# A ring of six input buffers with paced loads, products of ones until data come, residual squares on ScalarE, and one weight load moved ahead

**Trace summary.** How to read it: one execution, slowest core, us unless ns; L and a number is a source line. 1 busy time by engine, 2 the same in 40 slices (tenths; PEclk the granted TensorE clock), 3 DMA queues, 4 the chain that set the end, 5 groups by cost and what they waited for, 6 DMA issues and landing times.

```text
span 418.6 us, 8710 instructions; the slowest of 8 cores (411.8 to 418.6 us)
## 1 busy us (share of the span) xinstructions
PE 395.1 (94%) x3587; PEld 372.3 (89%) x3587; DVE 183.8 (44%) x562; ACT 137.0 (33%) x310; POOL 53.4 (13%) x102
## 2 busy tenths in 40 slices
PE   1999999999999999989998999799999999999896
PEld 1999999999999999867786559699999999999896
DVE  2663223034431113598853631476655656000274
ACT  3655854130020001366542314244333333111141
POOL 1410270030010021082210000110000000000030
PEclk9999999999999999999998989999999999999989
DMA  7889534043353078089999906998898888888301
GB/s 193 243 250 279 167 100 126 13 135 106 108 154 99 2 230 222 2 247 240 333 330 322 323 8 202 317 333 305 276 295 286 284 278 263 279 291 286 137 2 52
DMA packets 29174, 84.97 MB, mean 203 GB/s; under 512 B 3988, under 2 KB 11352, under 8 KB 27728
## 3 DMA queue, kind: packets, MB, share of 16 engines
q1 hardware_dynamic: 27552, 75.10, 56.7%
q0 software_dynamic: 1584, 9.34, 7.5%
HBM read 82.93 MB, written 1.49 MB: 202 GB/s over the span
## 4 chain that ended last, share of the span: by engine, by line
PE 80%; DMA 11%; DVE 5%; ACT 1%; issue 1%; SPq 1%; DVEq 0%; ACTq 0%
PE pp L607 32%; PE pp L956 30%; DMA kw_t<-in_k_win 4%; PE pp L658 4%; DMA w_ple<-in_w_ple 3%; DMA v_c<-in_pool_v,row_ids 3%; DMA w_raw<-in_w_c 2%; PE pp L967 1%; PE pp L774 1%; PE pp L632 1%; PE pp L937 1%; PE pp L748 1%; PE pp L719 1%; DVE x L1702 1%; SPq L430 1%
## 5 line engine op out<-in xcount | busy, mean ns | idle before, releaser
L607 PE MATMUL pp<-w_hi,x_lo 128*128 128x256 f32 (+1 forms) x184 | 51.9, 282 | 0.0
L607 PE MATMUL pp<-w_hi,x_hi 128*128 128x256 f32 (+1 forms) x184 | 51.8, 281 | 0.0
L607 PE MATMUL pp<-w_lo,x_hi 128*128 128x256 f32 (+1 forms) x184 | 51.8, 281 | 0.0
L607 PE MATMUL pp<-x_hi,w_hi 128*128 128x344 f32 (+1 forms) x144 | 46.6, 324 | 0.0
L607 PE MATMUL pp<-x_hi,w_lo 128*128 128x344 f32 (+1 forms) x144 | 46.0, 319 | 0.0
L607 PE MATMUL pp<-x_lo,w_hi 128*128 128x344 f32 (+1 forms) x144 | 45.9, 319 | 0.0
L956 PE MATMUL pp<-xg,table 128*128 128x134 f32 x368 | 43.5, 277 | 0.0
L956 PEld LDWEIGHTS pp<-xg,table 128*128 128x128 f32 x368 | 42.8, 189 | 0.0
L1262 ACT ACTIVATE conv<-up,taps 128x134 f32<-128x134 f32 x44 | 21.7, 498 | 49.3 <-DVE up L1713 49.3
L1126 ACT ACTIVATE probs<-probs,neg_max 128x1024 f32<-128x1024 f32 (+1 forms) x16 | 15.0, 937 | 61.6 <-DVE neg_max L1467 61.6
L607 PEld LDWEIGHTS pp<-w_hi,x_hi 128*128 128x128 f32 x184 | 34.7, 189 | 0.0
(11 more groups left out here) (275 smaller groups left out, 680.9 us busy)
## 6 DMA issues: line engine op xcount, KB each, us to landing
table<-in_w_up SPq DMA_DIRECT2D x22, 512.0 KB, 4.6
tw_l<-in_w_up SPq DMA_DIRECT2D x16, 512.0 KB, 4.9
w_raw<-in_w_kv SPq DMA_DIRECT2D x20, 256.0 KB, 4.8
xn<-in_x_rows SPq DMA_DIRECT2D x8, 512.0 KB, 4.6
table<-forget_rows SPq DMA_DIRECT2D x8, 512.0 KB, 10.4
table<-in_w_down SPq DMA_DIRECT2D x8, 512.0 KB, 4.3
x_raw<-in_x_t SPq DMA_DIRECT2D x7, 514.0 KB, 5.4
table<-in_w_out SPq DMA_DIRECT2D x6, 512.0 KB, 20.9
```

The lines of the kernel that those rows point to most:

```text
L607: ins = nc.tensor.matmul(out, a[p], b[q], start=first and part == 0, stop=last and part == 2)
```

**Timings so far.**

- time, median of 3 runs: 419.41 us (419.38 to 420.02)
- the profiled execution: 420.44 us; span of its slowest core 418.6 us, of all cores 411.8 to 418.6 us
- TensorE (PE) busy: 395.1 us, 94% of the span
- VectorE (DVE), ScalarE (ACT), GpSimd (POOL) busy: 183.8, 137.0, 53.4 us
- the chain that ended last: PE 80%, DMA 11%, DVE 5%, ACT 1%
- DMA: 84.97 MB, mean 203 GB/s

**Computes.**

```
h = rmsnorm(x) @ w_in          # queries, keys, values, forget gates; 1028 rows x 1024, per core
mix = [forgetting attention, 8 heads | dilated window attention, 8 heads]
x1 = x + rmsnorm(mix @ w_out)                       # 134 rows per core from here on
u  = rmsnorm(x1) @ w_up ; hcv = conv_b + width-3 causal convolution of u
x2 = x1 + rmsnorm((gelu(a) * b) @ w_down)           # a, b: the halves of hcv
y  = x2 + sigmoid(rmsnorm(x2) @ w_ple_gate) * (p @ w_ple)
```

**Modification.** It does four things. The two rings of three input buffers become one ring of six in the same memory, used by the slices and then by the rows; SyncE waits for the landing of earlier pieces before it issues later ones, sends the second pair of weight slices ahead of slice 2, and the small constants wait for weight piece 7; `gains` goes by ScalarE's queue. TensorE takes 14 products of a matrix of ones by itself before it waits for the first data, and VectorE, not GpSimd, fills the ones. The squares of the residual are taken on ScalarE, right behind each gain, and not on GpSimd. `w_ple` is issued ahead of tiles 8 to 11.

```diff
+INPUTS = 6
+WARM_UP = 14
-    x_raw = sb(early, "x_raw", [P, 3, TOK], side="right")
-    xn = sb(early, "xn", [P, 3, D_MODEL], side="right")
+    x_in = sb(early, "x_in", [P, INPUTS, TOK], side="right")
+    x_raw = lambda k: x_in[:, k % INPUTS, :]
+    x_row = lambda t: x_in[:ROWS[t], (KT + t) % INPUTS, 0:D_MODEL]
...
             def load_x(k):
-                if k >= 3:
-                    sp.wait_ge(sem("x_lo_ready"), k - 2)
-                    sp.wait_ge(sem("x_own_ready"), k - 2)
-                sp.dma_start(x_raw[:, k % 3, :], d["x_t"][k]).then_inc(sem(f"x_loaded{k % 3}"), 16)
+                if k >= INPUTS:
+                    sp.wait_ge(sem("x_lo_ready"), k - INPUTS + 1)
+                    sp.wait_ge(sem("x_own_ready"), k - INPUTS + 1)
+                sp.dma_start(x_raw(k), d["x_t"][k]).then_inc(sem(input_loaded(k)[0]), 16)
...
-            sp.dma_start(gains[:, :, :], d["gains"]).then_inc(sem("gains_loaded"), 16)
-            sp.dma_start(x_raw[:, 0, 0:HEAD_COLS], d["x_t"][0][:, 0:HEAD_COLS]).then_inc(sem("x_head_loaded"), 16)
+            sp.dma_start(x_raw(0)[:, 0:HEAD_COLS], d["x_t"][0][:, 0:HEAD_COLS]).then_inc(sem("x_head_loaded"), 16)
             load_w(0)
-            sp.dma_start(x_raw[:, 0, HEAD_COLS:], d["x_t"][0][:, HEAD_COLS:]).then_inc(sem("x_loaded0"), 16)
+            sp.dma_start(x_raw(0)[:, HEAD_COLS:], d["x_t"][0][:, HEAD_COLS:]).then_inc(sem(input_loaded(0)[0]), 16)
+            sp.wait_ge(sem("x_head_loaded"), 16)
             load_x(1)
+            load_w(1)
+            wait_input(0)
             load_x(2)
-            load_w(1)
             load_x(3)
+            load_w(2)
+            wait_input(1)
             load_x(4)
-            load_w(2)
+            wait_input(2)
             load_x(5)
+            load_w(3)
+            wait_input(3)
             load_x(6)
-            load_w(3)
             load_x(7)
             for n in range(4, 8):
                 load_w(n)
+            sp.wait_ge(sem("w_loaded3"), 32)
...
             sp.wait_ge(sem("mixed_b"), HEADS)
-            for i in range(8, RING):
-                load_tile(i)
             sp.dma_start(w_ple[:, :, :], d["w_ple"]).then_inc(sem("ple_loaded"), 16)
-            for i in range(RING, len(tiles)):
+            for i in range(8, len(tiles)):
                 load_tile(i)
...
-            for q, x in ((0, x1), (1, x2)):
-                for k in range(KT):
-                    pool.wait_ge(sem("x_ready"), KT * q + k + 1)
-                    if k == 0:
-                        pool.wait_ge(sem("summed"), 1 + 2 * q)
-                    nc.gpsimd.tensor_tensor(square[:, k, :], x[:, k, :], x[:, k, :], ALU.mult)\
-                        .then_inc(sem("pool_squared"), 1)
...
+            pe.wait_ge(sem("ones_ready"), 1)
+            for _ in range(WARM_UP):
+                nc.tensor.matmul(pp[:, 7, 0:P], ones[:, :], ones[:, :], start=True, stop=True)
...
+            act.dma_start(gains[:, :, :], d["gains"]).then_inc(sem("gains_loaded"), 16)
...
                     nc.scalar.activation(xg[:, k, :], x[:, k, :], ACT.Copy, scale=gains[:, row, k:k + 1])\
                         .then_inc(sem("xg_ready"), 1)
+                    nc.scalar.activation(square[:, k, :], x[:, k, :], ACT.Square).then_inc(sem("x_squared"), 1)
...
+            nc.vector.memset(ones[:, :], 1.0).then_inc(sem("ones_ready"), 1)
```

More of the change, by code:

```diff
@@ L244, in build @@
     KEY_JOBS_END = job_at[("K", 5, 2)] + 1
+    x_raw = lambda k: x_in[:, k % INPUTS, :]
+    x_row = lambda t: x_in[:ROWS[t], (KT + t) % INPUTS, 0:D_MODEL]
+    input_loaded = lambda i: (f"input_loaded{i % INPUTS}", 16 * (i // INPUTS + 1))
     def wait_evacuated(eng, n):
@@ L330, in load_x @@
             def load_x(k):
-                if k >= 3:
-                    sp.wait_ge(sem("x_lo_ready"), k - 2)
-                    sp.wait_ge(sem("x_own_ready"), k - 2)
-                sp.dma_start(x_raw[:, k % 3, :], d["x_t"][k]).then_inc(sem(f"x_loaded{k % 3}"), 16)
+                if k >= INPUTS:
+                    sp.wait_ge(sem("x_lo_ready"), k - INPUTS + 1)
+                    sp.wait_ge(sem("x_own_ready"), k - INPUTS + 1)
+                sp.dma_start(x_raw(k), d["x_t"][k]).then_inc(sem(input_loaded(k)[0]), 16)
             def load_rows(t):
[L337 to L340, removed]
+                if t < INPUTS:
+                    sp.wait_ge(sem("x_lo_ready"), KT + t - INPUTS + 1)
+                    sp.wait_ge(sem("x_own_ready"), KT + t - INPUTS + 1)
+                else:
+                    sp.wait_ge(sem("squared"), t - INPUTS + 1)
+                sp.dma_start(x_row(t), d["x_rows"][t * P:t * P + ROWS[t], :]).then_inc(sem(input_loaded(KT + t)[0]), 16)
             def load_w(n):
@@ L347, in load_w, with wait_input @@
                 sp.dma_start(w_raw[:, n % 4, :, 0:V_COLS[min(c, 2)]], src).then_inc(sem(f"w_loaded{n % 4}"), 16)
-            sp.dma_start(gains[:, :, :], d["gains"]).then_inc(sem("gains_loaded"), 16)
-            sp.dma_start(x_raw[:, 0, 0:HEAD_COLS], d["x_t"][0][:, 0:HEAD_COLS]).then_inc(sem("x_head_loaded"), 16)
+            def wait_input(i):
+                sp.wait_ge(sem(input_loaded(i)[0]), input_loaded(i)[1])
+            sp.dma_start(x_raw(0)[:, 0:HEAD_COLS], d["x_t"][0][:, 0:HEAD_COLS]).then_inc(sem("x_head_loaded"), 16)
             load_w(0)
-            sp.dma_start(x_raw[:, 0, HEAD_COLS:], d["x_t"][0][:, HEAD_COLS:]).then_inc(sem("x_loaded0"), 16)
+            sp.dma_start(x_raw(0)[:, HEAD_COLS:], d["x_t"][0][:, HEAD_COLS:]).then_inc(sem(input_loaded(0)[0]), 16)
+            sp.wait_ge(sem("x_head_loaded"), 16)
             load_x(1)
+            load_w(1)
+            wait_input(0)
             load_x(2)
-            load_w(1)
             load_x(3)
+            load_w(2)
+            wait_input(1)
             load_x(4)
-            load_w(2)
+            wait_input(2)
             load_x(5)
+            load_w(3)
+            wait_input(3)
             load_x(6)
-            load_w(3)
             load_x(7)
@@ L460, in _ @@
             nc.gpsimd.memset(mean_of[:, :], 1.0 / D_MODEL)
-            nc.gpsimd.memset(ones[:, :], 1.0).then_inc(sem("ones_ready"), 1)
             pool.wait_ge(sem("gains_loaded"), 16)
             for k in range(KT):
-                pool.wait_ge(sem(f"x_loaded{k % 3}"), 16 * (k // 3 + 1))
-                nc.gpsimd.tensor_scalar(x_own[:, k, :], x_raw[:, k % 3, OWN0:TOK], gains[:, 4, k:k + 1], None, ALU.mult)\
+                pool.wait_ge(sem(input_loaded(k)[0]), input_loaded(k)[1])
+                nc.gpsimd.tensor_scalar(x_own[:, k, :], x_raw(k)[:, OWN0:TOK], gains[:, 4, k:k + 1], None, ALU.mult)\
                     .then_inc(sem("x_own_ready"), 1)
@@ L588, in _ @@
             nc.gpsimd.tensor_copy(up[:, :, HALO + OWN:HALO + OWN + 2], state[:, :, :]).then_inc(sem("state_put"), 1)
-            for q, x in ((0, x1), (1, x2)):
-                for k in range(KT):
-                    pool.wait_ge(sem("x_ready"), KT * q + k + 1)
-                    if k == 0:
-                        pool.wait_ge(sem("summed"), 1 + 2 * q)
-                    nc.gpsimd.tensor_tensor(square[:, k, :], x[:, k, :], x[:, k, :], ALU.mult)\
-                        .then_inc(sem("pool_squared"), 1)
[L596 to L600, removed]
+            pool.wait_ge(sem("up_read"), UT)
+            nc.gpsimd.tensor_copy(conv_new[:, 0], up[:, :, OWN:OWN + 2])
+            nc.gpsimd.tensor_copy(conv_new[:, 1], up[:, :, UW - 2:UW]).then_inc(sem("conv_stored_ready"), 1)
         @block.tensor
@@ L1023, in _ @@
             two_tiles(UP0, ("xg_ready", 1))
-            tile(UP0 + 2, pp[:, 2, 0:T], xg, halfway=lambda: mean_squares(1, "pool_squared", KT))
+            tile(UP0 + 2, pp[:, 2, 0:T], xg, halfway=lambda: mean_squares(1, "x_squared", KT))
             for j in range(3, UT):
@@ L1044, in _ @@
             two_tiles(GATE0, ("xg_ready", KT + 1))
-            tile(GATE0 + 2, pp[:, 2, 0:T], xg, halfway=lambda: mean_squares(3, "pool_squared", 2 * KT))
+            tile(GATE0 + 2, pp[:, 2, 0:T], xg, halfway=lambda: mean_squares(3, "x_squared", 2 * KT))
             for m in range(3, KT):
@@ L1053, in split_x @@
             def split_x(k, c0=0):
-                act.wait_ge(sem(f"x_loaded{k % 3}"), 16 * (k // 3 + 1))
-                nc.scalar.activation(x_hi[:, k, c0:], x_raw[:, k % 3, c0:], ACT.Copy, scale=gains[:, 4, k:k + 1])\
+                act.wait_ge(sem(input_loaded(k)[0]), input_loaded(k)[1])
+                nc.scalar.activation(x_hi[:, k, c0:], x_raw(k)[:, c0:], ACT.Copy, scale=gains[:, 4, k:k + 1])\
                     .then_inc(sem("x_hi_ready"), 1)
@@ L1067, in square_rows @@
             def square_rows(t):
-                act.wait_ge(sem(f"rows_loaded{t % 3}"), 16 * (t // 3 + 1))
-                x = xn[:ROWS[t], t % 3, :]
+                act.wait_ge(sem(input_loaded(KT + t)[0]), input_loaded(KT + t)[1])
+                x = x_row(t)
```

(8 more changed lines are left out.)

**Estimate beforehand.** The prediction took TensorE to bound the kernel almost everywhere, so only its waits and slow stretches counted. Start 3.9, embedding weights 1.8 and squares 2.4 us made 8.1 us off 419.4, so 411.3 us, range 408.5 to 415.

**Effect.** Run time went down by 1.0%.

The changed kernel takes 415.69 us (median of 4, 414.94 to 415.77) against 419.39 us (median of 4) for the kernel before: a ratio of 0.9898, 95% interval 0.9877 to 0.9919. That is 3.7 us faster; 8.1 us were forecast, and the time lies above the forecast's range of 408.5 to 415. The profiled execution took 414.94 us, and its cores 409.1 to 413.1 us. Disturbed executions are left out of all figures, which leaves one time and no interval for one experiment (input slices not loaded).

A forecast was written before the change was run, and what follows sets the result against it.

The forecast's parts named there:

- The start: At the kernel's beginning: earlier first weights and faster first products, less about one us waiting for slice 1; 3.9 us net.
- The products of ones: Before the first data: they move TensorE's five us at its lower clock into the empty start; 2.4 us.
- The slower way: Between slices: paced loads leave gaps, TensorE's clock falls, costing more than all gains; about 421 us, chance of slower 0.02.
- The embedding weights: At the embedding: issued ahead of the four tiles, its weights come in time and end TensorE's wait; 1.8 us.
- The squares: In two sub-layers: without GpSimd's squaring, slices come some 0.2 us sooner each; 1.2 us per sub-layer, 2.4 us in all.

**Why the prediction was right in direction and wrong in size.**

**Main cause.** Most of the gain comes from moving the residual squares from GpSimd to ScalarE. In the traces the two stretches that hold these squares shrank from 129.1 to 127.8 us and from 22.6 to 21.0 us (means of eight cores), 2.9 us of the 3.8 us by which the mean span shrank. With that part alone put into the kernel before, the two stretches measure 127.9 and 21.0 us. The new start, from which 3.9 us were forecast, brings nothing: with it alone the kernel took 1.0042 times the time of the kernel before (0.9999 to 1.0084). What the early load of the embedding weights adds was not measured by itself.

**The start, forecast 3.9 us, measured none.** The step that failed is the net sum of the start: 2.5 us for earlier data, plus 2.4 us for slice 0 at the higher clock, less one wait of 1 us for slice 1. The first two came about: TensorE began at 7.1 instead of 9.2 us, and 24 products of slice 0 were done by 10.4 us on the core that before finished them near 13.1 us. But I charged only one wait of 1 us against them. TensorE waited for slice 1 on all eight cores (0.7 to 2.4 us) and again for slice 2 on seven of them (0.5 to 2.0 us); with 0.4 us for slice 4 on one core these waits make 3.0 us in the mean, where the kernel before had none. The end of the eight-slice loop came at 34.8 us, against 34.7 us before. What bounds the first 16 us is the supply of input slices, and TensorE's earlier start was turned into waiting. With slices 1 to 7 not loaded and all else kept, the same point came at 30.4 us, with no wait on the way.

The sum never set what TensorE takes against what the loads bring. From slice 1 on TensorE eats a slice and half a weight piece, some 650 KB, in 2.9 us, that is 228 GB/s, and from 2 to 14 us a core moved only 214 to 258 GB/s (205 to 228 GB/s before), with the DMA engines busy for 0.81 to 0.94 of the time. By an estimate at 240 GB/s the first three slices and two weight pieces, 2.12 MB, take 8.8 us, and with slice 3 and a third weight piece, in flight at the same time, 2.92 MB take 12.2 us. On one core slice 2, issued with slice 3 and a weight piece, took 6.5 us to land, and its splitting 3.1 us more. The paced order changed which bytes came first, but hardly when slice 2 was complete: taking the waits out of the issue order left the time at a ratio of 0.9902 against 0.9898. The Trainium skill, in "DMA: Bandwidth & Descriptors", section "Bandwidth", gives about 358 GB/s as a core's share of the memory when both cores of a domain stream. Core 4 of the changed kernel shows 338 GB/s in its best 2 us up to 20 us, and 219 GB/s from 2 to 14 us, so a forecast has to use the early windows.

**The products of ones, forecast 2.4 us.** They do bring TensorE to its higher level before the data come: 28 instructions took 4.82 us, 0.17 us each, and the products behind them 0.12 us. With the supply of slices out of the way, taking the ones out moved the end of the loop from 30.4 to 32.2 us. So their worth is 1.8 us, less than I said, since TensorE climbs by itself after 13 slow products on one core and about 18 in the mean, and not after all 24. The trace of the kernel before shows it too: 13 to 25 slow products by core, 19 in the mean. With the slices loaded, taking them out moved that point by only 0.3 us, from 34.8 to 35.1 us, so in this kernel nearly all of it is hidden. The Trainium skill says in "TensorE: Matmul & The Clock Gate", section "What's actually happening", that the throttled level is the default and activity releases it; the slow first products and the quick ones behind the ones agree.

**The slower way, named with 421 us: TensorE falls back to its lower clock in the gaps between slices.** That came about in part, on one core: after standing still for 2.4 us for slice 1, core 4 had a granted clock of 0.56 to 0.59 from 14 to 18 us, did 23 products where 38 fit, and lost 1.6 us. It ended last in that execution. With the start alone, the core that had waited 2.5 and then 3.3 us got 0.50 and ended at 421.6 us, and the clock fell on six of the eight cores, behind waits of 1.8 to 3.3 us. With slices 1 to 7 left out, and so without the waits, the clock fell on no core. So gaps made by an earlier start can cost more than they give, on the core that sets the time. I gave this 2 chances in 100 and should have put its cost into the sum as a part of the likeliest case.

**A second new wait.** On four of eight cores TensorE waited 1.0 to 1.5 us for the last of the small constants at the end of the loop; before, on one core, 1.5 us. In the change they are issued only when a late weight piece has landed, at 29.8 us on core 4, and the last landed at 36.0 us. No run took that wait away alone, so its share is read from the trace only.

**The embedding weights, forecast 1.8 us, not measured by themselves.** The wait is gone on all cores in all five traces with the early load. With the late load it stood on four of eight cores in each of three traces: 1.8, 0.9, 0.4 and 0.2 us in the kernel before, 2.3, 1.7, 0.6 and 0.5 us with only the squares moved, 1.6, 1.5, 1.4 and 0.8 us with only the start changed. The mean over the eight cores is 0.4, 0.6 and 0.7 us, but in all three the core that ended last had one of the long ones (1.8, 2.3 and 1.5 us). Taken off each core's span, the waits would shorten the longest span by 1.8, 0.6 and 1.5 us; that is an estimate. By difference it comes to about as much: the span in the mean over the cores and executions was 417.4 us before, 415.0 us with the squares alone, 418.3 us with the start alone and 414.3 us with the whole change without the waits among its first loads, which leaves 1.6 us, with a standard error of 0.6 us, if the parts add up. No run had this part alone, so whether the forecast held stays open.

**The squares, forecast 2.4 us, measured 2.9 us.** The mechanism was right. VectorE's residual addition of 128x134 took 0.51 us beside GpSimd's square and takes 0.29 us without it; in the second sub-layer one of the two additions of a slice took 0.2 us longer beside it (the one of 6 columns about 0.40 instead of 0.16 us, or the one of 128 columns 0.50 instead of 0.28 us). Slices came every 0.64 us (first sub-layer) and 0.71 us (second) and come every 0.50 us now. The 0.50 us is set by ScalarE, which does a gain and a square per slice, and no longer by VectorE, which needs 0.42 us in the first sub-layer and 0.49 us in the second. TensorE's 32 products with the new slices went from 5.04 to 4.24 us and from 5.5 to 4.24 us, 0.8 and 1.3 us; the last slices had come quicker before too, so this is less than eight times the step. The stretches show 1.3 and 1.6 us. The rest is a part that I had not counted: with the squares late, VectorE's sum of them was late too, and TensorE waited 0.24 and 0.27 us for it before the mean product on one core. Neither wait is left. The Trainium skill states in "SBUF — State Buffer", section "SBUF: two separate sides", that a VectorE instruction with two SBUF inputs contends with a GpSimd instruction that reads SBUF; the additions, 0.51 us against 0.29 us, agree.

**The sum.** Forecast were 3.9 + 1.8 + 2.4 = 8.1 us. Measured in the mean span were -0.1 us up to the last query product, 1.0 us from there to the first embedding product (0.4 us of it a wait that is gone, the rest within the scatter of the attention, which this stretch shows from kernel to kernel), and 2.9 us from the squares, 3.8 us in all; in the time, 3.7 us. The times of the parts alone do not add up to it: 0.9954 for the squares and 1.0042 for the start make 0.9996, against 0.9898. The early embedding load and the scatter of the slowest core have to fill that gap, and no run here separates them.

**What to carry to other kernels.**

Before adding up what an earlier start gives, follow the next two or three pieces of data to where each is complete and prepared, at the rate that the windows of that very stretch show with all cores loading, and see whether the engine would only wait there; the gain is the shift of the last such point, not of the first. A wait read on one core is not the wait of all: read it on every core and in more than one trace, and take it off each core's span, since the time is that of the core that ends last. When a helper engine works beside VectorE on SBUF, look at the same instruction with and without it: here the move of one small operation was worth more than a rebuilt start.

**What the runs showed that I had not expected.**

- Loads in flight together slow each other. Slice 2 (514 KB), issued at 6.27 us beside slice 3, landed after 6.50 us; landing took 5.4 us in the median for a slice before (core 1) and 7.7 us after (core 4), with more of them in flight.
- The granted clock of the profile reads 1.00 while the first products take 0.22 us each, in the kernel before and in the runs without ones; it reads 0.50 to 0.59 only when the clock falls later on. The pace of the products shows the first climb, the column does not.
- A gap did not always bring the clock down: core 5 of the changed kernel stood still for 1.3 and again 2.0 us and went on at 1.00; core 4 stood still for slices once, for 2.4 us, and fell. In the kernel before the clock fell on one core during the second hand-over, where TensorE had waited 1.4 us for the first slice and a few tenths at most between the next ones: 0.50 from 399.5 to 401.5 us, and the 32 products took 6.1 us instead of 5.5 us. That was the slowest core, the one whose rows the forecast was made from. With only the start changed it happened there on one core too, and in none of the traces with the squares moved.
- A change at the start shifts the point where the queries end by its full amount (4.4 us earlier, 148.2 to 143.8 us), but the end of the kernel by less certain amounts: the attention between differs by up to 3.2 us in the mean from run to run.
